# Spreading the sample values with VectorE shuffles, and a later queue entry for the state update

### Which function is being tuned?

```python
# decode step of one head, c = 1 token:  S_t = gamma * S_{t-1} + k_t^T v_t ;  o_t = q_t S_t
s_new = gamma * s0 + einsum('bjhd,bjhe->bhde', k, v)
o = einsum('bihd,bhde->bihe', q, s_new)
...
out = (silu(g) * groupnorm(o)) @ w_out
```

### What does the change do?

The DMA of a value row now writes it to four partitions only (0, 32, 64 and 96), and one in-place `stream_shuffle` of VectorE, with a mask that takes partition 0 of each group of 32, copies it to the other 31 of the group; pairs of bf16 are moved as one 32-bit word. The shuffle is a generator of its own, which enters VectorE's queue when the model puts the DMA 5 us behind and no norm is being handed over (`handoff`). ScalarE's products then wait in the model for the shuffle plus 1.0 us, where they waited for the DMA plus 4. The update `stto` enters VectorE's queue only when the model puts its ScalarE products 0.3 us behind. One GpSimd `memset` of `vbc` is added before the first retention.

```diff
@@ -1386,13 +1386,25 @@
                     loads[u] = load(where[u][0], sret[u // 4, u % 4], where[u][1])
             busy = []
 
+            def v_spread(b, p, v, x):
+
+                while handoff or not past(x, 5):
+                    yield 0.2
+                w = v.bitcast(F32)
+                loads['v', b, p] = P.op('dve', lambda h: h.stream_shuffle(out=w, in_=w, mask=[0] * 32), ins=[w], outs=[w])
+
             def v_load(b, p):
                 if b < nb1[0]:
-                    src = vscr[b:b + 1, 2 * p:2 * p + 2, :].rearrange("o a b -> o (a b)").to_broadcast([128, 1024])
-                    loads['v', b, p] = load(vA[p], src, ('vb', p), ins=['vscr%d' % h for h in (2 * p, 2 * p + 1)])
+                    vs, k = {p: vA[p]}, p
                 elif b < 16 and p == 1:
-                    src = vscr[b:b + 1, :, :].rearrange("o a b -> o (a b)").to_broadcast([128, 2048])
-                    loads['v', b, 0] = loads['v', b, 1] = load(vB[b % 2], src, ('vb', b % 2), ins=['vscr%d' % h for h in range(4)])
+                    vs, k = {i: vB[b % 2][:, 1024 * i:1024 * i + 1024] for i in range(2)}, b % 2
+                else:
+                    return
+                for i, v in vs.items():
+                    src = vscr[b:b + 1, 2 * i:2 * i + 2, :].rearrange("o a b -> o (a b)")
+                    x = P.dma('sp', [(v[32 * j:32 * j + 1, :], src) for j in range(4)], ins=['vscr%d' % h for h in range(2 * i, 2 * i + 2)],
+                              outs=[v], sem=('vb', k, i))
+                    sd.add(v_spread(b, i, v, x))
             t0 = P.free['pe']
             sd.add(loader())
             yield 0.1
@@ -1425,17 +1437,17 @@
                         yield 0.2
                     s = where[u][0]
                     tu = P.free['pe']
-                    while not past(loads['v', b, hd // 2], 4):
+                    while ('v', b, hd // 2) not in loads or not past(loads['v', b, hd // 2], 1.0):
                         yield 0.2
                     kv = kvB[u % 2] if late else psS[:].rearrange("p c e -> p (c e)")
                     vv = vB[b % 2][:, 512 * hd:512 * hd + 512] if late else vA[hd // 2][:, 512 * (hd % 2):512 * (hd % 2) + 512]
                     for c in range(2):
-                        act(kv[:, 512 * c:512 * c + 512], vv, ACT.Copy, scale=kS[:, hd, c, b:b + 1])
+                        xa = act(kv[:, 512 * c:512 * c + 512], vv, ACT.Copy, scale=kS[:, hd, c, b:b + 1])
                     if hd % 2 and b + 1 < nb1[0]:
                         v_load(b + 1, hd // 2)
                     if late and b > nb1[0] and hd == 0:
                         v_load(b + 1, 1)
-                    while handoff or out[0] < b or not past(loads[u], 8):
+                    while handoff or out[0] < b or not past(loads[u], 8) or not past(xa, 0.3):
                         yield 0.2
                     x = stto(s, s, gam[hd], kv, ALU.mult, ALU.add)
                     yield x
@@ -1551,6 +1563,7 @@
         ffn(hA, FA, exitN(hA, C_NM1), xn, entry=5, at_down=lambda: ring.update(b=psM + [psU]))
         load(cs[:], csd[:, :, 0:NXA].rearrange("c p n -> p c n"), 'cs')
         P.dma('sp', [(nps_prev[:, :, :], sp_prev.rearrange("(b j) d -> b j d", j=15)[:, 1:15, :])], sem='npsprev', is_out=True)
+        P.op('pool', lambda h: h.memset(vbc[:], 0.0), outs=[vbc[:]])
         cent = sd.add(cast_gen(9.0))
         ret(0, hA, FA0, B3, A3, exitN(hA, C_NF1))
```

### What does the profiler show before the change?

One profiled execution on the slowest core, in us unless ns is written; L12 is line 12 of the kernel. 1 busy time (PEld: TensorE's weight loads), 2 busy tenths in 40 slices (PEclk: granted clock), 3 DMA queues, 4 the chain that ended last, 5 costly groups with the idle time before them and its releaser, 6 DMA issues.

```text
span 1628.4 us, 28211 instructions; the slowest of 8 cores (1611.8 to 1628.4 us)
## 1 busy us (share of the span) xinstructions
PE 1562.4 (96%) x9774; PEld 892.9 (55%) x9774; DVE 764.2 (47%) x1517; ACT 672.4 (41%) x1234; POOL 363.6 (22%) x589
## 2 busy tenths in 40 slices
PE   5999999999999999999999979999899999999996
PEld 3666666655555664444454434465455546666664
DVE  4632223653746563544654623375664747322225
ACT  3410112257565834454554324436665473110122
POOL 5210000443515211110110000024423336001001
PEclk9999999999999999999999999999999999999998
DMA  9496856687796798799989987677935231213434
GB/s 219 155 197 149 179 135 140 104 147 144 157 161 131 175 228 276 208 227 201 234 268 265 227 243 239 218 160 145 188 73 101 53 85 55 100 54 96 67 53 105
DMA packets 89609, 259.07 MB, mean 159 GB/s; under 512 B 18144, under 2 KB 26592, under 8 KB 89456
## 3 DMA queue, kind: packets, MB, share of 16 engines
q0 software_dynamic: 32656, 114.57, 38.7%
q1 hardware_dynamic: 56816, 142.71, 29.2%
HBM read 254.88 MB, written 75.89 MB: 203 GB/s over the span
## 4 chain that ended last, share of the span: by engine, by line
PE 81%; DMA 7%; DVE 4%; issue 2%; ACT 2%; POOL 2%; SPq 0%; DVEq 0%; POOLq 0%; ACTq 0%
PE pm L498 69%; PE psU L498 6%; PE psS L498 5%; DMA nrs<-fb 2%; DMA hA<-sret 1%; PE pm L506 1%; DMA fb<-sret 1%; ACT on L515 1%; DMA npp<-U 1%; ACT U L515 1%; DVE U L522 1%; DMA fb<-xtok 1%; DMA snb<-U 1%; DVE rot L522 1%; POOL U L522 1%
## 5 line engine op out<-in xcount | busy, mean ns | idle before, releaser
L498 PE MATMUL pm<-xn,w 128*128 128x512 bf16 (+7 forms) x4432 | 784.3, 335 | 4.5 <-DVE rot L522 3.1
L498 PEld LDWEIGHTS pm<-xn,w 128*128 128x128 bf16 x4432 | 430.3, 98 | 327.1 <-issue 16.6
L498 PE MATMUL pm<-U,w 128*128 128x512 bf16 (+6 forms) x2326 | 403.6, 330 | 3.6 <-DVE hB L522 2.2
L498 PEld LDWEIGHTS pm<-U,w 128*128 128x128 bf16 x2326 | 224.9, 98 | 163.7 <-issue 8.5
L522 DVE TENSOR_TENSOR U<-pm,rot 128x512 bf16<-128x512 f32 (+6 forms) x208 | 122.4, 588 | 372.2 <-PE pm L498 359.0
L515 ACT ACTIVATE rot<-pm 128x512 bf16<-128x512 f32 (+6 forms) x190 | 98.6, 519 | 400.4 <-PE pm L498 400.4
L522 DVE TENSOR_TENSOR hB<-pm,hB 128x347 f32<-128x347 f32 (+4 forms) x146 | 77.1, 543 | 77.9 <-PE pm L498 77.3
L498 PE MATMUL pm<-w,xn 128*128 128x512 bf16 (+1 forms) x608 | 113.3, 346 | 0.0
L522 POOL TENSOR_TENSOR U<-rot 128x352 bf16<-128x352 f32 (+2 forms) x96 | 95.1, 1011 | 68.1 <-DVE rot L522 68.1
L522 DVE TENSOR_TENSOR hA<-pm,hA 128x512 f32<-128x512 f32 (+4 forms) x127 | 72.7, 581 | 74.7 <-PE pm L498 74.4
L522 DVE TENSOR_TENSOR rot<-pm,cs_sb 128x352 f32<-128x352 f32 (+2 forms) x164 | 76.5, 512 | 26.6 <-POOL U L522 13.7
(11 more groups left out here) (220 smaller groups left out, 1444.2 us busy)
## 6 DMA issues: line engine op xcount, KB each, us to landing
w<-c_gu POOLq DMA_DIRECT2D x54, 512.0 KB, 8.2
fb<-sret SPq DMA_DIRECT2D x38, 512.0 KB, 8.6
nrs<-fb SPq DMA_DIRECT2D x38, 512.0 KB, 8.2
w<-w_gu POOLq DMA_DIRECT2D x34, 512.0 KB, 8.7
c_gu<-w SPq DMA_DIRECT2D x22, 512.0 KB, 6.9
w<-w_d POOLq DMA_DIRECT2D x32, 352.0 KB, 5.1
w<-c_d POOLq DMA_DIRECT2D x32, 352.0 KB, 4.7
w<-w_qk POOLq DMA_DIRECT2D x16, 512.0 KB, 11.3
```

What stands on the lines that cost most here:

```text
L498: return P.op('pe', lambda h: h.matmul(out, lhsT=lhsT, rhs=rhs, start=start, stop=stop, skip_group_check=skip), ins=[lhsT, rhs], outs=[out ...
```

### How long did it take before?

| | us |
|---|---|
| time, median of 3 runs (lowest) | 1621.87 (1619.49) |
| the profiled execution's own time | 1629.96 |
| its span, slowest core (core 2) | 1628.4 |
| spans of the 8 cores | 1611.8 to 1628.4 |
| TensorE busy, share of the span | 1562.4, 96% |
| VectorE busy | 764.2, 47% |
| ScalarE busy | 672.4, 41% |
| GpSimd busy | 363.6, 22% |

### What was predicted before the run?

TensorE was taken to bound the kernel where the change acts. From 1621.9 us, 5 to 10 us come off and evictions behind shuffles give back 1 to 2: 1615 us, 8 in 10 between 1603 and 1626.

### What happened to the run time?

Run time stayed within half a per cent, down by 0.45%.

The changed kernel takes 1616.68 us in the median of 20 runs, the kernel before 1623.79 us beside it; the ratio is 0.9955, with a 95% interval of 0.994 to 0.997. The gain is about 7 us. The slowest core of the profiled execution spans 1614.1 us where it was 1628.4, and the eight cores lie between 1608.1 and 1614.1 us where they lay between 1611.8 and 1628.4: it is the late cores that came in.

The account below looks back on a forecast made before the run.

Parts of the forecast that it names:

- the main step: Between 570 and 1180 us: about 8 MB less value traffic lets states land a little earlier, shrinking TensorE's 8.0 and 2.2 us waits.
- TensorE's two waits that were priced: 570 to 1180 us: 8.0 us for ScalarE's cast behind a late state update, 2.2 us for an eviction; both would shrink.
- VectorE's 23.9 us of waiting for states in flight: VectorE's in-order queue, 570 to 1180 us: the update stood 23.9 us, once 11.2, and TensorE's two named waits hung on it.
- The rest of the idle time: TensorE's other idle time, such as the 6.9 us after 1080, was to stay mostly.
- 8 MB as 34 us of transfer: 32 value broadcasts of 256 KB become four rows each; at 244 GB/s about 34 us over a stage of 600, 6%.
- The shuffles were put at 22 us in all: 32 added shuffles at VectorE's mean of 0.68 us: 22 us on an engine busy about half the time.
- Their rows' issues: Some 100 more DMA issues at 0.38 us each: 38 us on a queue off the path.
- 1 to 2 us given back by evictions behind shuffles: VectorE's queue: evictions standing behind the added shuffles cost 1 to 2 us of the 5 to 10 us gain.
- the 7.2 us of waiting for ScalarE's products: VectorE's queue, 570 to 1180 us: the update's 7.2 us wait for ScalarE's products is removed, most of it off TensorE's path.
- The way to slower: A shuffle enters VectorE's queue before its row lands (8.1 us median, 24.2 most); slower by over 2% had chance 0.04.
- the 1655 us of the prediction: Time if five of 32 shuffles held VectorE's queue 8 us each beyond what the banks cover: about 1655 us.

### Why was the prediction right, and which of its steps was not?

The measured time, 1616.68 us, is 1.7 us from the 1615 that were forecast, and the main step held: the gain is DMA traffic, and it reaches TensorE through VectorE's in-order queue. The proof is a kernel in which only the bytes of the value rows were cut, with no shuffle, no later entry and the order of the kernel before on every engine's queue: it took 1616.96 us, a ratio to the kernel before of 0.9956 (0.9938 to 0.9974). (It leaves out most of the spread of the rows, so the values there are old; and fewer bytes are fewer packets in it.) With the full bytes put back into the changed kernel it took 1627.97 us, a ratio of 1.0012 (0.9991 to 1.0032). The later entry of the update alone, with the old traffic, gave 0.9999 (0.9969 to 1.003). In these kernels, and in those named below, the key transposes of the second retention are made by TensorE and not by the DMA; that alone gave the kernel before a ratio of 0.9998, and the changed kernel takes 1617.2 us with it.

Point by point:

- TensorE's two waits that were priced, 8.0 us for a cast behind a late update and 2.2 us for an eviction, vanished, and so did VectorE's 23.9 us of waiting for states in flight. On core 2, the slowest of the profile before, TensorE's idle time between 570 and 1180 us fell from 19.6 to 5.4 us. They were not the only waits of that stretch, as the prediction had it: seven smaller ones, among them 3.1 us for VectorE's `rot` and 1.8 and 1.6 us for ScalarE's `on`, came to 8.7 us, and waits of this kind still come to 4.9. The rest of the idle time was expected to stay mostly: of the 6.9 us between 1080 and 1180, 4.5 were left. The kernel's median fell by less than that core's span (7 and 15.9 us): the profiled execution of before was one of the longer ones (1629.96 us), and which cores are late differs from one execution to the next.

- The traffic was sized by bytes: 8 MB as 34 us of transfer, 6% of a stage of 600 us. The bytes were right and the price was not: it took the mean rate of all transfers, 244 GB/s. On core 2 of the kernel before, the 24 rows of 256 KB, 6.3 MB, alone took 10.6% of the 16 DMA engines' time between 570 and 1000 us, which is 46 us of all 16, where the mean rate gives 26. So the relief was larger than forecast. On core 2 the share of DMA's busy time between 570 and 1180 us fell from 0.86 to 0.75, an eighth, while the rate fell from 222 to 211 GB/s. The median landing of a state in the buffer `fb` went from 8.6 to 6.0 us there.

- The shuffles were put at 22 us in all, from VectorE's mean of 0.68 us for an instruction; they are 22.9 us, 728 ns each. Their rows' issues were put at 0.38 us each; they took 0.25 in the median, and nothing waited for one. The Trainium skill, page "VectorE: DVE Perf Modes", section "The perf-mode tier table (the rule you actually need)", gives about 2400 ns for a stream shuffle of 2048 elements; a quarter of it, 600 ns, is an estimate for 512 elements from that page, by proportion alone and with no fixed part for an instruction. The trace has 726 to 730 ns, a fifth longer.

- The step that failed is what the shuffles give back and what the later entry is worth. The prediction had "1 to 2 us given back by evictions behind shuffles", and the 7.2 us of waiting for ScalarE's products "most of it off TensorE's path". With shuffles and small rows but without the later entry the kernel took 1624.85 us, a ratio of 1.0008 (0.9989 to 1.0028), against 1617.2 us and 0.9951 with both: the give-back is then the whole gain, 7.7 us by the medians, and the later entry saves it. In the kernel without it VectorE stood up to 2.7 us before an update whose products ScalarE had yet to write; evictions, two shuffles of 0.73 us and a norm came behind it, and TensorE waited 3.1 us for that norm's output. With both parts nothing is given back that shows (1617.2 us, against 1616.96 with the smaller rows alone). So in the sum the two misses cancelled, which was luck and was not reckoned.

- Left open is why the same kind of wait costs nothing in one order and 7 us in another. In the kernel with fewer bytes alone VectorE waited 7.1 us for the products of the updates in `fb`, and once 2.7 us for one in `hA` at the same place, about 1050 us, and the gain was there in full. Whether the shuffles' own time or the shifted places of the updates made it dear was not separated. On the core that was followed, TensorE also had more idle time in two other stretches of the kernel without the later entry (2.5 and 4.0 us, beside 2.9 us in the one told above); their cause is not shown.

- The way to slower was a shuffle that enters the queue before its row has landed, priced from landings of 8.1 us in the median. (These count 16 writes into the scratch too; the rows alone took 8.5.) It did not occur: on core 2 of the changed kernel the last packet of a row ended 2.8 us after its first issue in the median, a shuffle began 7.2 us after it at the earliest and 11.7 in the median, and no shuffle waited on any core. With the rows at their old size it does occur: on the slowest core shuffles then waited 41.5 us for their rows in all, 9.8 us at most at once, and the kernel took 1627.97 us, 11 us more than with small rows; the 1655 us of the prediction had five waits of 8 us reach TensorE whole. So the same cut in bytes that sped the states up made the shuffles safe.

### What carries over to other kernels?

Where an engine that evicts for TensorE also takes work that hangs on a transfer, look at how long the head of its queue waits for that transfer: a wait of 9.2 us for a state at the head of VectorE's queue was followed by 8.0 us of TensorE's, in a stage where TensorE was busy 97% of the time. A row that all partitions need was cheaper here sent to four partitions and spread on the chip (22.9 us of a VectorE that is half idle for 8 MB of transfers), but the spreading instruction goes into the same queue, so test it together with the place at which the work around it enters. Try a part of a change both alone and in the company of the other part: the later entry of the update was worth nothing alone and the whole gain behind the shuffles.

### What did the runs show of the hardware?

The broadcast rows took more DMA time than their share of the bytes. Two kernels with the same order on every queue differ in the rows alone: the first writes each value row to 128 partitions, the second to 4 from the second sample on. Core 4 between 570 and 1000 us, the first kernel, then the second (queue: packets, MB, share of 16 engines):

```profile
q1 hardware_dynamic: 23218, 69.86, 57.8%
q0 software_dynamic: 8754, 31.67, 31.6%
```

```profile
q1 hardware_dynamic: 20815, 66.44, 48.8%
q0 software_dynamic: 9050, 32.88, 30.9%
```

The first queue moved 4.9% fewer bytes in 15.6% less time. The trace's packets say whose time it was. The value rows are the queue's packets of 2 KB: in the first kernel 3072 of them, 6.29 MB, took 11.3% of the engines' time, 1.8% for a MB; in the second 344 took 0.8%. Its packets of 4 KB, which are the states in and out and other tensors, took 0.70% for a MB in the first kernel and 0.69% in the second. So the rows cost 2.5 times as much for a byte, and their own time is the queue's whole saving; the other transfers that moved into the window used up a part of it. The median packet of 2 KB took 84 ns and the median one of 4 KB 159, but 16% of the small ones took over 500 ns, and these held more than half of the rows' time. On core 0 of the first kernel, where no state was late, the rows took 8.0%. Why some packets of a row take so long was not measured.
